# Transposing softmax weights with VectorE blocks and a DMA round trip

**Profile.** The page is one execution under the profiler, slowest core; times in us unless marked ns, Lnnn a source line. Parts: engine busy times, 40 slices in busy tenths (PEclk is TensorE's granted clock), DMA queues, the critical chain, the costliest instruction groups (busy, mean ns, idle before and its releaser), DMA issues.

```text
span 168.2 us, 3130 instructions; the slowest of 8 cores (167.1 to 168.2 us)
## 1 busy us (share of the span) xinstructions
PE 164.5 (98%) x1219; PEld 143.0 (85%) x1219; DVE 117.1 (70%) x205; ACT 98.7 (59%) x176; POOL 38.8 (23%) x33
## 2 busy tenths in 40 slices
PE   7999999999999999999999999999999999999993
PEld 7999999999999898788888588776687888798893
DVE  0567768979799896998995844985944810896512
ACT  3489978900691854939674369776385422964300
POOL 3930000029800001928304404622300000000000
PEclk9999999999999999999999999999999999999999
DMA  6899899990008158048178879998370198930012
GB/s 142 209 287 314 208 281 323 289 360 31 8 1 208 40 181 300 23 148 310 49 262 239 239 103 224 216 370 199 57 221 6 5 226 178 311 157 4 0 66 64
DMA packets 11791, 28.84 MB, mean 171 GB/s; under 512 B 1176, under 2 KB 3712, under 8 KB 10496
## 3 DMA queue, kind: packets, MB, share of 16 engines
q1 hardware_dynamic: 11776, 28.64, 59.4%
HBM read 28.07 MB, written 0.56 MB: 170 GB/s over the span
## 4 chain that ended last, share of the span: by engine, by line
PE 98%; DVE 0%; issue 0%; POOL 0%; POOLq 0%
PE ps L1148 28%; PE ps L1089 16%; PE ps L1091 16%; PE ps L1090 16%; PE ps L1085 8%; PE ps L1286 4%; PE ps L1214 3%; PE ps L1166 3%; PE ps L1313 3%; PE ps L1245 1%; PE ps L1264 1%; DVE o_sb L1080 0%; PE ps L1326 0%; PE ps L1332 0%; PE ps L1198 0%
## 5 line engine op out<-in xcount | busy, mean ns | idle before, releaser
L815 DVE TENSOR_TENSOR w_lo<-w_raw,w_hi 128x1024 fp32r<-128x1024 f32 (+1 forms) x28 | 37.5, 1368 | 13.9 <-ACT w_hi L525 13.9
L525 ACT CAST w_hi<-w_raw 128x1024 fp32r<-128x1024 f32 (+1 forms) x28 | 26.5, 986 | 14.7 <-DVE x_sq L809 7.6
L1148 PE MATMUL ps<-kf_hi,hT_hi 128*128 128x256 f32 (+1 forms) x128 | 34.3, 287 | 0.0
L1148 PE MATMUL ps<-kf_hi,hT_lo 128*128 128x256 f32 (+1 forms) x128 | 34.0, 283 | 0.0
L1148 PE MATMUL ps<-kf_lo,hT_hi 128*128 128x256 f32 (+1 forms) x128 | 33.8, 282 | 0.0
L1089 PE MATMUL ps<-w_hi,hT_hi 128*128 128x512 f32 x64 | 25.8, 402 | 0.0
L1091 PE MATMUL ps<-w_hi,hT_lo 128*128 128x512 f32 x64 | 25.0, 390 | 0.0
L1090 PE MATMUL ps<-w_lo,hT_hi 128*128 128x512 f32 x64 | 25.0, 390 | 0.0
L1148 PEld LDWEIGHTS ps<-kf_hi,hT_hi 128*128 128x128 f32 x128 | 23.6, 193 | 0.0
L1148 PEld LDWEIGHTS ps<-kf_hi,hT_lo 128*128 128x128 f32 x128 | 23.2, 188 | 0.0
L1148 PEld LDWEIGHTS ps<-kf_lo,hT_hi 128*128 128x128 f32 x128 | 23.1, 188 | 0.0
(11 more groups left out here) (173 smaller groups left out, 304.0 us busy)
## 6 DMA issues: line engine op xcount, KB each, us to landing
w_raw<-w_main_in SPq DMA_DIRECT2D x10, 1024.0 KB, 8.2
xs<-xT_in SPq DMA_DIRECT2D x15, 256.0 KB, 6.9
kf_raw<-w_kf_in SPq DMA_DIRECT2D x8, 260.0 KB, 8.2
spare_lo<-c_rows_dram SPq DMA_DIRECT2D x8, 256.0 KB, 8.1
w_raw<-w_out_in SPq DMA_DIRECT2D x2, 1024.0 KB, 8.0
last_raw<-w_out_in SPq DMA_DIRECT2D x2, 1024.0 KB, 13.7
kv_raw<-xqT_in SPq DMA_DIRECT2D x2, 512.0 KB, 15.2
w_raw<-w_sm_in SPq DMA_DIRECT2D x2, 512.0 KB, 5.5
```

The source lines that it names most:

```text
L525: nc.scalar.copy(w_hi[SLOT[chunk]][:, ks, 0:c], raw_of(chunk)[:, ks, 0:c]).then_inc(s_whi, 1)
L815: nc.vector.tensor_tensor(w_lo[s][:, ks, 0:c], raw_of(chunk)[:, ks, 0:c], f32(w_hi[s][:, ks, 0:c]), ALU.subtract).then_inc(s_wlo, 1)
L1148: mm = nc.tensor.matmul(dst, (hT_hi, hT_hi, hT_lo)[term][:, t, k, :], (kf_hi, kf_lo, kf_hi)[term][:, k, cols_k], start=(k == 0 and term == ...
```

**Timings so far.**

- time, median of 3 runs: 169.86 us (169.72 to 169.87)
- the profiled execution: 169.99 us, span of its slowest core 168.2 us
- spans of the 8 cores: 167.1 to 168.2 us
- PE busy (share of the span): 164.5 us (98%)
- DVE busy: 117.1 us (70%)
- ACT busy: 98.7 us (59%)
- POOL busy: 38.8 us (23%)
- chain that ended last: PE 98%, of it transposes (line 1085) 8%
- DMA: 28.84 MB, 59.4% of 16 engines' span on the main queue
- granted TensorE clock, cores: 0.998 to 1.000

**Task.**

```python
h = rms_norm(x) ; proj = h @ w_in            # q, k, v, gate of groups A and B, forget columns
# group A: window of two 64-token chunks, 8 query heads on 2 key heads, learned sinks, T5 bias
p = exp(scores - m); p = p / (sum(p) + exp(sink - m)); ya = p @ v
# group B: 8 heads, causal over all 1024 keys, with c = cumsum(log_sigmoid(f + b))
s = q @ k.T / 8 + c_t - c_s                  # keys s <= t only
yb = softmax(s) @ v
out = x + concat(ya * silu(g_A), yb * silu(g_B)) @ w_out
```

**Modification.** For group A and for pairs 0 to 2 of group B the 44 TensorE transposes and the 11 copies out of PSUM are gone. In their place VectorE transposes the 32 x 32 blocks inside the probabilities (one instruction for each unit, 128 x 512 or 128 x 1024), four DMAs write the blocks to a DRAM buffer in an order that puts them right, and one DMA for each unit (one for all of group A) reads them back, runs of 512 or 1024 bytes per piece. Pair 3 is still transposed by TensorE: L3 and H3 behind V7, J3 behind the projection GB. The transposes of the query tile QA stand inside V3, the value tiles use two PSUM banks in turn, there is one probability buffer where there were two, and the lists of the DMA queue, ScalarE and VectorE are reordered. Store and reload move 2 x 0.79 MB for each pair and 2 x 0.52 MB for group A, 5.8 MB in all on each core.

```diff
+BLOCK = 32
+BY_DRAM = 3
+PAIR_KEYS = HALF + SEQ
...
-    ("L0", "act"), ("H0", "dve"), ("J0", "act"), ("A0", "act"), ("A1", "dve"),
-    ("L1", "act"), ("H1", "dve"), ("J1", "act"), ("gate_a", "act"),
-    ("L2", "act"), ("H2", "dve"), ("J2", "act"), ("L3", "act"), ("H3", "dve"), ("J3", "act"), ("gate_b", "act")]
+    turn for p in range(BY_DRAM, NP) for turn in [("gate_a", "act")][:p == NP - 1] + [
+        (f"L{p}", "act"), (f"H{p}", "dve"), (f"J{p}", "act")]] + [("gate_b", "act")]
...
-        prob_high = [place(f"prob_high{i}", [P, 2, HALF], F32, r_kv + 4096 * i) for i in range(2)]
-        prob_low = [place(f"prob_low{i}", [P, 1, HALF], F32, r_kv + 8192 + 2048 * i) for i in range(2)]
+        prob_high = place("prob_high", [P, 2, HALF], F32, r_kv)
+        prob_low = place("prob_low", [P, 1, HALF], F32, r_kv + 10240)
+        blocks_b = place("blocks_b", [P, 4, 12, BLOCK], F32, r_kv + 4096)
...
-        pT_a = place("pT_a", [P, NP, 2, P], F32, o_q + 4096)
+        pT_a = place("pT_a", [P, 4, NP, 2, BLOCK], F32, o_q + 4096)
...
-        def pT_tile(p, u, k):
-            return pT_b(p, u)[:, k // 4, k % 4 * P:(k % 4 + 1) * P]
+            return (spare_lo[:, 2 + p, :, :] if u else spare_hi[:, 2 + p, 1:2, :]).rearrange("p b c -> p (b c)")
+
+        def pT_tile(p, u, k, r):
+            if p >= BY_DRAM:
+                return pT_b(p, u)[:, k * P:(k + 1) * P][:, seat(r, u, p)]
+            half = ((u + p) % 2 == 1) != (r == 1)
+            return pT_b(p, u).rearrange("p (g k q) -> p g k q", g=4, q=BLOCK)[:, 2 * half:2 * half + 2, k, :]
 
         def prob_b(p, u):
-            return (prob_high if u else prob_low)[p % 2]
+            return prob_high if u else prob_low
+
+        def store_blocks(eng, blocks, i):
+            tiles = blocks.shape[2]
+            run = tiles * BLOCK
+            for g in range(4):
+                dst = bass.AP(tensor=turned_dram.tensor, offset=P * PAIR_KEYS * i + g * run,
+                              ap=[[4 * run, BLOCK], [4 * run * BLOCK, 4], [1, run]])
+                eng.dma_start(dst, blocks[g * BLOCK:(g + 1) * BLOCK].rearrange("p j k q -> p j (k q)")).then_inc(
+                    s_blocks[i], 16)
+
+        def load_turned(eng, dst, i, first_tile, tiles, run, done):
+            eng.wait_ge(s_blocks[i], 64)
+            src = bass.AP(tensor=turned_dram.tensor, offset=P * PAIR_KEYS * i + first_tile * BLOCK,
+                          ap=[[4 * run, P], [run, 4], [1, tiles * BLOCK]])
+            eng.dma_start(dst, src).then_inc(done, 16)
...
+            def store_b(p):
+                sp.wait_ge(s_tr, unit_no(p, 1))
+                store_blocks(sp, blocks_b[:, :, :, :], p)
+
+            def store_a():
+                sp.wait_ge(s_tra, 1)
+                store_blocks(sp, blocks_a[:, :, :, :], BY_DRAM)
+
+            def load_a():
+                load_turned(sp, pT_a[:, :, :, :, :].rearrange("p g j u q -> p g (j u q)"), BY_DRAM, 0, 2 * NP,
+                            2 * NP * BLOCK, s_turned[2 * BY_DRAM])
+
+            def load_b(p):
+                sp.wait_ge(s_proj, proj_no(f"V{p + 2}"))
+                for u in range(2):
+                    load_turned(sp, pT_b(p, u).rearrange("p (g r) -> p g r", g=4), p, 4 * u, 4 + 4 * u, PAIR_KEYS // 4,
+                                s_turned[2 * p + u])
+
...
             load_c(1)
+            load_w("GB", [0])
             load_c(2)
-            load_w("GB")
+            store_b(0)
+            load_w("GB", [1])
+            store_a()
             load_c(3)
-            load_w("WO0")
-
-            sp.wait_ge(s_S, unit_no(3, 1))
-            for half in range(2):
-                ks = slice(4 * half, 4 * half + 4)
-                sp.dma_start(last_raw[:, ks, :], w_out[:, ks, HALF:DM]).then_inc(s_last[half], 16)
-            sp.wait_ge(s_T, turned_no("J2"))
+            store_b(1)
+            load_a()
+            load_b(0)
+            load_out(0, 0)
+            store_b(2)
+            load_b(1)
+            load_out(0, 1)
+            load_b(2)
+            load_out(1, 0)
+            load_out(1, 1)
+            sp.wait_ge(s_T, turned_no("J3"))
...
             exp_scores(0, 0)
             exp_scores(0, 1)
             store_turned("QA")
-            store_low(0)
             split_hi("GA", [3])
             store_v(3)
-            store_last(0)
             exp_a()
             nc.scalar.preload_act_table_set("exp_and_others")
             tanh_gate(0, gate_a)
             exp_scores(1, 0)
             exp_scores(1, 1)
-            split_hi("GB", range(2))
-            store_probs_a()
+            split_hi("GB", [0])
             store_v(4)
-            store_low(1)
-            store_last(1)
+            split_hi("GB", [1])
             exp_scores(2, 0)
             exp_scores(2, 1)
-            split_hi("GB", range(2, 4))
             store_v(5)
-            store_gate_T(0)
-            store_low(2)
-            store_last(2)
+            split_hi("GB", [2])
             exp_scores(3, 0)
             exp_scores(3, 1)
+            split_hi("GB", [3])
             store_v(6)
+            store_gate_T(0)
+            split_hi("WO0", range(2))
+            store_v(7)
             store_low(3)
-            store_last(3)
-            split_hi("WO0", range(3))
-            store_v(7)
-            split_hi("WO0", [3])
+            split_hi("WO0", range(2, 4))
             store_y_hi(0)
             tanh_gate(1, gate_b)
+            store_last(3)
...
-                if p >= 2:
-                    dve.wait_ge(s_T, turned_no(f"{'LJ'[u]}{p - 2}"))
+                if p > BY_DRAM:
+                    dve.wait_ge(s_blocks[BY_DRAM - 1], 64)
+                elif p > 0:
+                    dve.wait_ge(s_tr, unit_no(p - 1, u))
...
+            def turn_blocks(p, u):
+                dve.wait_ge(s_E, unit_no(p, u))
+                if p > 0 and u == 0:
+                    dve.wait_ge(s_blocks[p - 1], 64)
+                nc.vector.transpose(blocks_b[:, :, 4 * u:4 + 8 * u, :].rearrange("p j k q -> p k j q"),
+                                    prob_b(p, u).rearrange("p b (k j q) -> p (b k) j q", j=4, q=BLOCK)).then_inc(s_tr, 1)
+
+            def turn_blocks_a():
+                dve.wait_ge(s_Ea, NH)
+                dve.wait_ge(s_ss, len(NORMED))
+                nc.vector.transpose(blocks_a[:, :, :, :].rearrange("p j n q -> p n j q"),
+                                    prob_a[:, :, :, :].rearrange("p n u (j q) -> p (n u) j q", q=BLOCK)).then_inc(s_tra, 1)
...
+            turn_blocks(0, 0)
+            turn_blocks(0, 1)
             bias_a(range(0, 4))
             split_lo("GA", [3])
             bias_a(range(4, NH))
             sink_args()
-            dens_b(0)
-            store_middle(0)
-            dens_a()
+            turn_blocks_a()
             bias_scores(1, 0)
             bias_scores(1, 1)
-            set_gate(0, gate_a, rd_a, (s_ard, 2))
-            split_lo("GB", [0])
-            dve.wait_ge(s_T, turned_no("A1"))
-            nc.vector.tensor_copy(pT_a[:, :, 1, :], turned("A1")).then_inc(s_Td, 1)
-            split_lo("GB", [1])
-            dens_b(1)
-            store_middle(1)
+            turn_blocks(1, 0)
+            turn_blocks(1, 1)
+            split_lo("GB", range(2))
+            dens_b(0)
             bias_scores(2, 0)
             bias_scores(2, 1)
+            dens_a()
+            set_gate(0, gate_a, rd_a, (s_ard, 2))
+            dens_b(1)
+            turn_blocks(2, 0)
+            turn_blocks(2, 1)
             split_lo("GB", [2])
-            weighed_a()
-            store_middle(2)
             bias_scores(3, 0)
             bias_scores(3, 1)
             split_lo("GB", [3])
             dens_b(2)
             dens_b(3)
             scale_dens_b()
+            weighed_a()
+            split_lo("WO0", range(2))
             store_middle(3)
-            split_lo("WO0", range(4))
+            split_lo("WO0", range(2, 4))
...
+            def values(t, inside=None):
                 if t == 0:
                     pe.wait_ge(s_kd, 7)
                 elif t == 1:
                     pe.wait_ge(s_xred, 1)
-                else:
-                    pe.wait_ge(s_v, t)
-                project(f"V{t}", "V", ps[:, v_bank(t), :], hT_hi[:, t], hT_lo[:, t], t == 0, t == NT - 1)
+                elif t == 2:
+                    pe.wait_ge(s_v, 2)
+                elif t > 3:
+                    pe.wait_ge(s_v, t - 1)
+                project(f"V{t}", "V", ps[:, v_bank(t), :], hT_hi[:, t], hT_lo[:, t], t == 0, t == NT - 1,
+                        inside)
...
-            def turn_probs_a():
-                for u in range(2):
-                    pe.wait_ge(s_Ea, NP * u + NP)
-                    into_turn_bank(f"A{u}")
-                    for p in range(NP):
-                        last = turn(turned(f"A{u}")[:, p, :], prob_a[:, p, u, :])
-                    last.then_inc(s_T, 1)
-
             def weigh_a():
-                pe.wait_ge(*turned_read("A0"))
```

(109 more changed lines are left out.)

11 lines of the change are left out of this document (3 added, 8 removed).

**After the run.** The edit cost 0.63% of the run time.

| | before | changed |
|---|---|---|
| time, median of 20 runs each | 170.12 us | 171.57 us (169.64 to 172.73) |
| ratio to the kernel before, 95% interval | | 1.0063 [1.0044, 1.0081] |
| the profiled execution, span of its slowest core | 168.2 us | 169.64 us, span 167.9 us |
| PE busy | 164.5 us (98%) | 159.8 us (95%) |
| DVE busy, ACT busy | 117.1, 98.7 us | 120.8, 94.6 us |

The kernel became slower by 0.6%, although TensorE has 4.7 us less to do. The ratio leaves out slow executions, those over 1.5% above the quickest of the same kernel, and so is smaller than the quotient of the two medians. The profiled execution is the quickest of the changed kernel's 20. It shows the waits, but not the whole of the median's loss; a part of the rest lies in the granted clock, further down.

What follows compares the result with a forecast made beforehand. The prediction took TensorE to bound the kernel where the change acts, busy 5.00 of 5 us between 110 and 130 us. Its sum was 169.9 - 5.2 (transposes) + 0.3 (broken matmul run) = 165.0 us, range 163.9 to 167.6.

Steps and rivals of the forecast that it cites:

- The transposes are worth 5.2 us, less 0.3 us for a broken run of wide matmuls: On TensorE: removing 44 transposes saves 4.8 to 5.6 us, taken as 5.2; QA's transposes inside V3 give back 0.3 us.
- Block transposes at the rate of other work: On VectorE: 692 ns for 128x512, 1220 ns for 128x1024; 7.0 us in all, against four copies of 692 ns removed.
- It works 3.84 and 2.62 us of 5, so this fits: VectorE's busy time per 5 us stretch before the change was claimed to leave room for 7.0 us of block transposes.
- about 1 us of slack: At pair 2, the tightest place: its bias and minimum must be read out before scores(3), with about 1 us spare.
- DMA gains 5.8 MB, most of it is hidden: On the DMA queue, 0.89 busy in 110 to 115 us, 0.13 in 125 to 130 us: most added traffic is hidden.
- the reloads are first needed behind GB: Group B's turned probabilities were claimed to be first needed behind projection GB, so most of the 5.8 MB is hidden.
- The slower rival: In-order DMA queue brings GB or output weights late by over 5 us, ending near 171.5 us; slower side's chance 0.09.

**Why the prediction was wrong.**

The forecast was 165.0 us from 169.9, a gain of 4.9 us; measured were 171.6 us against 170.1, a loss of 0.6% by the ratio of 1.0063.

The main cause: at the full clock TensorE no longer sets the time of the last third. It waits for VectorE and for what hangs on the output weights, neither of which comes earlier by as much as TensorE does, since the stores and reloads of the turned probabilities share the one DMA queue with key biases and weights. So it gives back what the removed transposes had freed. In the profiled execution its waits behind 100 us come to 1.7 to 4.5 us on every core; before there were none. Two things show that this is where the gain went. Taken off the spans, the waits leave 163.2 to 164.5 us on the eight cores, against 167.1 to 168.2 us before. And on a chip whose clock was granted at 0.81 the changed kernel waits for nothing behind 100 us on any core, with the same DMA, and is faster by 5.0 us (185.19 against 190.23 us).

Point by point:

- **The transposes are worth 5.2 us, less 0.3 us for a broken run of wide matmuls: right.** TensorE's busy time fell by 4.7 us, from 164.5 to 159.8 us, against 4.9 us forecast; no run shows the 0.3 us by itself. With the round trip's traffic taken away at full clock, the two cores on which TensorE had to wait for nothing or for 0.2 us ended at 163.2 and 163.7 us, against 167.1 to 168.2 us for the cores of the kernel before.
- **Block transposes at the rate of other work: right.** 710 ns and 1216 ns were measured for 128x512 and 128x1024, against 692 and 1220 ns assumed.
- **"It works 3.84 and 2.62 us of 5, so this fits": VectorE has room for the block transposes, with about 1 us of slack ahead of the scores of pair 3, scores(3). This is the first step that failed.** VectorE's work was counted and its new wait was not. There is one block buffer, so the transposes of pair 1 wait until the store of pair 0 has landed. That store stands in one queue behind key biases and weights and landed 13.6 us after its last issue; VectorE stood 1.5 to 6.1 us for it. Its list is in order, so the bias of pair 2 came late, and scores(3) waited up to 1.5 us for it. The last split of GB (making the low weights of that projection), which frees the raw buffer for output weights, began at 133.4 us on the slowest core, at 131.4 us in the kernel before, while TensorE began the products with the turned probabilities at 143.5 us, before at 147.3 us.
- **"DMA gains 5.8 MB, most of it is hidden", in time in which the DMA engines were free: the second step that failed.** The free time was there, a share of 0.13 in 125 to 130 us. But it was also what gave the output weights an empty queue: in the kernel before, the second half of the first ones was issued at 132.6 us, behind 5 us without any transfer, and ScalarE never waited for it. With the round trip the share is 0.94 in 125 to 130 us and, on the slowest core, never below 0.84 from 100 to 155 us. ScalarE could take up the second half of the first output weights only 10.5 us after its issue on the slowest core. It waited 5.1 to 6.6 us for it on the eight cores, and the tanh of gate B stands behind it in ScalarE's list; TensorE waited 0.6 to 1.9 us for that gate. The prediction never asked how much earlier this chain could come. In the kernel before gate B was ready 1.6 to 1.9 us ahead of its use, and TensorE was to be pulled ahead by 4.9 us. After the change the gate is ready at 146.9 to 150.5 us (before at 149.2 to 150.0 us), and TensorE wants it at 146.4 to 148.9 us. Without the round trip's traffic, on the two cores that waited for nothing or for 0.2 us, it was ready at 144.4 us. That the reloads are first needed behind GB was true but not enough. Of the 24 us for which TensorE waited on the eight cores together, 10.8 us were for gate B, 3.8 us for scores(3), 3.7 us for the low part of the last y, and 1.0 us for a reload; for 4.8 us, at the products with the turned probabilities, the profile names no cause.
- **The slower rival was near the mechanism and had too small a chance.** It said that the one in-order queue, whose issues wait for block transposes and value tiles, brings the weights late by more than the 5 us gained, ending near 171.5 us, and it was part of a side that got 0.09. The last output weights were indeed issued at 135.7 to 139.0 us, before at 132.2 to 133.1 us. But it named neither VectorE's wait for a store nor the clock, so that its 171.5 us meets the measured 171.6 us is in part luck.

Waits are not all. In the 20 runs the 101 cores with granted clock 1.00 took 166.9 us in the mean, the 48 at 0.99 took 168.3 us and the 11 at 0.98 took 169.8 us, and in 15 of the 20 runs the slowest core was one of the latter two kinds. In the other five it had clock 1.00 and a span of up to 171.0 us; of these only the quickest was profiled, and longer waits in the others are likely but not shown. The kernel before, in whose profiled execution TensorE was idle for 0.04 us or less from 100 to 160 us on every core, had 0.997 to 1.000 on every core of six runs beside the experiments. On profiled cores the clock fell after TensorE had stood. Core 1 of the profiled execution of the changed kernel (columns as in the stretches above):

```profile
...
145.00:150.00 5.00, 3.35 (x90) 2.90 (x87) 2.15 (x4) 1.48 (x3) 0.00 (x0) 1.00 0.94 304
150.00:155.00 5.00, 4.08 (x21) 3.28 (x21) 4.33 (x7) 3.67 (x6) 0.00 (x0) 0.74 0.17 65
155.00:160.00 5.00, 5.00 (x28) 4.30 (x26) 2.20 (x3) 0.06 (x1) 0.00 (x0) 0.91 0.00 0
...
```

TensorE was idle for 1.65 us of the first stretch, and in the next two the mean granted clock is 0.74 and 0.91, between its levels of 2.4 and 1.2 GHz. That is 5 x 0.26 + 5 x 0.09 = 1.75 us of full clock lost at most, and 1.5 us if only the time counts in which TensorE worked: about as much again as the pause. Since the kernel ends with its slowest core, and any of eight can catch such a fall, it fits that 19 of the 20 runs are above the 169.64 us of the profiled one.

What is not shown is how the loss divides. Taking away only the reloads' wait for landing did not help (172.7 us against 170.2 to 171.8 us for the kernel before on that chip). With the first store's wait alone taken away (a second block buffer), two cores with a mean clock of 1.00 and 0.98 still stood 5.5 and 4.0 us and ended at 170.0 and 170.3 us. With the traffic alone taken away, cores on which VectorE waited 5.4 to 6.1 us ended at 170.2 to 171.3 us, though there the memsets that stood in for the reloads held VectorE up by 4 us as well. Each alone leaves waits; the kernel without both has only been run at a clock of 0.81, where the changed kernel waits for nothing behind 100 us either.

**What to carry to other kernels.**

Work that is moved from the engine that is full to one with free time brings a new wait with it: price the wait (a buffer that is free only when a store has landed, behind all that stands in its queue) and not just the busy time. Before traffic is called hidden, look at which transfers share the queue and which in-order lists stand behind them; here a tanh was late because of weights ahead of it. Look for slack behind the engine that is full as well: what it is given by others must come earlier by as much as it does, and here a chain with 1.6 us to spare was asked for nearly 5. A pause of TensorE can cost about itself again in clock, and a change is to be judged at the clock that the chip grants.

**What the runs showed of the hardware.**

- The same two kernels stand at 1.006 to each other at granted clock 1.00 and at 0.973 at 0.81: the sign of a change can hang on the chip on which it is timed.
- Pauses of TensorE of 1.65 to 2.6 us in 5 us were followed by a lower granted clock on some cores (0.74 in the changed kernel, 0.66 on two cores without the traffic) and by none on others: 1.8 us on core 4 of the changed kernel, and 3.3 us on a core with the second buffer, kept 1.00.
- Four stores of 4 KB each, issued behind 2.5 MB in the same queue, were waited for by VectorE up to 6.1 us, and so were four of 192 KB.
- With GpSimd memsets back to back beside it, a VectorE operation on 8 columns took 3.9 to 4.2 us on six cores, 0.23 us in the kernel before.
